# Where the gate row of a diffusion mixer is multiplied, and which slot an eighth v tile takes: one Trainium2 kernel, eight cores

## The chip, the cores and the metric

One Trainium2 chip, all 8 of its cores; each core runs the same program on one of the 8 batch rows and they exchange nothing. The time is the device time of the slowest core in microseconds (us). Engines are named as in the profile: PE (TensorE matmul), PEld (its weight loads), DVE (VectorE), ACT (ScalarE), POOL (GpSimd) and SP, which here only issues DMAs. L912 is line 912 of the kernel before.

## The reference, cut to what matters

```python
sh_x, sc_x, g_x = ada_mod(c[:, None, :], ada_w, ada_b)          # silu(c) @ ada_w + b, split in three
zx = project(x, sh_x, sc_x, norm_g, w_in)                       # rmsnorm, scale and shift, @ w_in
xa_x, ga_x, u_x, v_x, gb_x = split_proj(zx)                     # five blocks of 1024 columns
xc_x = short_conv(xa_x, conv_w, conv_b)                         # width 4
y_l, _, _ = rglru_bidir(xc_x, hf_c, hb_c, *lru_p)               # two scans; start states from the context
y_s = chunk_sgu(gelu(u_x), gelu(v_x), ln_g, ln_b, w_s, b_s)     # v: layer norm, then mixed by w_s
x_new = x + g_x * mixer_out(y_l, ga_x, y_s, gb_x, w_out)        # silu(ga), silu(gb), @ w_out
return rmsnorm(x_new, final_g)
```

Per core there are 2048 latent tokens and 256 context tokens of width 1024. Of the context only the xa block is needed, so that it has no v tile. `g_x` is one row of 1024 numbers, the same for all tokens, and it is used in the last line but one only.

## The kernel before, in words

Each engine has its own hand-written program (`pe_program`, `act_program`, `dve_program`, `pool_program`, `sync_program`); engines wait for each other by semaphores that count up. Nothing reorders the work: an instruction that waits holds everything behind it on its engine.

**The v stage** runs from about 45 to 145 us over nine slots `s_`, one for each pair of 128-token tiles. Slot 4 (`CSLOT`) is the pair of context tiles. In slot `s_` PE transposes the pair of slot `s_`+1 (`pe_tr`, L992) and then multiplies the two v tiles of its own pair (`pe_v`, L912, 32 matmuls); slot 4 has no v tile. ACT squares the tiles for the norm (`act_sq`), writes half of the transposed pair (`act_xm`) and the gelu of v (`act_v`). DVE does, in slot `s_` and in this order: the statistics of the former slot's second v tile (`dve_bn`, L708 to L712), the normalisation of the former slot's first (`dve_vhat`, L718), small sums (`dve_ms`, L723), the other half of the transposed pair (`dve_xm`, L737), two scaled tiles for the next transposes (`dve_xs`, L730), `dve_vhat` of the former second tile, and `dve_bn` of its own first tile. Between `dve_bn` and `dve_vhat`, and between `dve_ms` and `dve_xs`, POOL computes one power for each tile. Two PSUM pairs (2 and 3) take, in turn, the v tiles, one tile `bt` (PE in slot 2, L1032; read by `dve_bt`, L757, in slot 3), and the three tiles of head 0's xa (`pe_xa`, L922, in slots 5, 7 and behind slot 8). A tile's matmuls wait until the tile two before it in this order has been read out.

**The gate row** comes last in the stage: PE waits for 4 MB of `ada_w` that POOL loaded in slot 2 into `adab`, and for the last v tile's gelu, and does 16 matmuls (L1045) of the broadcast silu(c) (`csb`, in the second half of `ystg`) with them into one PSUM pair. ACT waits for them ahead of its first silu of the heads (L568); DVE adds the bias row, loaded into `gxb`, from that pair (L835).

**The heads** h = 0 to 7, 38.3 us each, follow on PE in the order ga, ga, gb, gates between the halves of gb and u (L933, L963), the two mix tiles (`pe_mix`, L949), and the three xa tiles of the next head (L922). Four PSUM pairs go round; `HEAD_ALLOC` lists the tiles in the order in which they are filled, `HEAD_FREE` in the order in which they are read out, and the i-th filled takes the pair of the i-th freed. By this the next head's third xa tile takes the pair of mix tile 0, which `dve_fin` (L701) frees. On DVE a head is: `dve_w` twice (L634), `dve_mix` twice (L694), `dve_fin` twice, nine conv steps (L621), the cast `xcb` (L628), `dve_u` twice (L640), two scans. `dve_fin` waits for a product of POOL (`pool_gg`, L689), which waits for both `dve_w`. POOL also issues the head's weight loads (L306, L309), and in its turns h = 1 to 4 one large load each: in turn 1 four rows of `w_out` blocks into the second half of `W16` (L367), in turns 2 to 4 `w_out` copied to bf16 in DRAM (L370).

**The output stage** (from 473 us) multiplies with `w_out` (L979); DVE scales with `gxb` (L873, L870), adds x (L876) and normalises (L884).

Of the kernel before, what the change touches and what calls it, by code (L numbers as in the profile page):

```python
# [12 lines left out]
T = 2048  # L13
# [21 lines left out]
def build_nc():  # L35
# [33 lines left out]
    with contextlib.ExitStack() as es:  # L69
# [41 lines left out]
        csb = ystg[:, T:T + 1024]  # L111
# [39 lines left out]
        def HEAD_ALLOC(h):  # L151
            g = [("g", h, j) for j in range(12)]
            ga, gb, u, mix = [[(n, h, i) for i in range(2)] for n in ("ga", "gb", "u", "mix")]
            a = [ga[0], ga[1], gb[0], g[0], g[1], gb[1], g[2], g[3], g[4], g[5],
                 g[6], g[7], u[0], g[8], g[9], g[10], u[1], g[11]]
            if h == 7:
                return a + mix
            return a + mix + [("xa", h + 1, i) for i in range(3)]

        def HEAD_FREE(h):  # L160
            g = [("g", h, j) for j in range(12)]
            ga, gb, u, mix = [[(n, h, i) for i in range(2)] for n in ("ga", "gb", "u", "mix")]
            a = [ga[0], ga[1], gb[0], g[0], g[1], g[2], g[3], gb[1], g[4], g[5],
                 g[6], g[7], g[8], u[0], g[9], g[10], g[11], u[1]] + mix
# [9 lines left out]

        fill = []
        nf = 0
        for s_ in range(9):
            mine = [] if s_ == CSLOT else [("v", 2 * xpair(s_), 0), ("v", 2 * xpair(s_) + 1, 0)]
            mine += {2: [("bt", 0, 0)], 5: [("xa", 0, 0)], 7: [("xa", 0, 1)], 8: [("xa", 0, 2), ("gx", 0, 0)]}.get(s_, [])
            for x in mine:  # L180
                fill.append((2 + nf % 2, x))
                nf += 1

        order = []
        freed_order = [("t", 0, 0), ("t", 0, 1), ("xa", 0, 2), ("gx", 0, 0)]
# [55 lines left out]
        def sync_program(e):  # L241
# [28 lines left out]
            e.dma_start(out=gxb[:], in_=bgrep_d[:, :]).then_inc(d_bg, 16)  # L270
# [17 lines left out]
            e.dma_start(out=Yfin[5], in_=yspill_d[5]).then_inc(d_yr, 16)  # L288
            e.wait_ge(v_fin, 16)
# [21 lines left out]
        def pool_program(e):  # L311
# [46 lines left out]
            for h in range(7):  # L358
# [7 lines left out]
                if h == 1:  # L366
                    e.dma_start(out=k3(W16[:, 4096:8192], 1024), in_=woutv[:, 8:12, :]).then_inc(d_wob[0], 16)  # L367
# [160 lines left out]
        def act_program(e):  # L528
# [232 lines left out]
        def dve_program(e):  # L761
# [42 lines left out]
            for s_ in range(9):  # L804
                if s_ >= 1 and s_ - 1 != CSLOT:
# [17 lines left out]
                if s_ >= 1 and s_ - 1 != CSLOT:  # L823
                    dve_vhat(e, 2 * xpair(s_ - 1) + 1)
                if s_ != CSLOT:
                    dve_bn(e, 2 * xpair(s_))
# [5 lines left out]
            e.wait_ge(p_gx, 1)  # L832
            e.wait_ge(d_bg, 16)
# [23 lines left out]
            dve_scan7(e)  # L857
            e.wait_ge(d_fg, 16)
# [85 lines left out]

        def pe_mix(e, h, i):
# [57 lines left out]
        def pe_program(e):  # L1003
# [36 lines left out]
            c = pe_free(e, "gx", 0, 0)  # L1040
            e.wait_ge(d_adg, 16)
            e.wait_ge(v_csb, 8)
            for hf in range(2):
                for k in range(8):
                    i = e.matmul(pslice(c + hf * 512, 512), lhsT=csb[:, k * 128:(k + 1) * 128], rhs=adab[:, k * 1024 + hf * 512:k * 1024 + (hf + 1) * 512],  # L1045
                                 start=(k == 0), stop=(k == 7))
            i.then_inc(p_gx)
            for h in range(8):
# [108 lines left out]
```

## Time and profile before

| | us |
|---|---|
| median of 3 timed runs | 570.24 (569.3 to 570.49) |
| the profiled execution: its own time | 568.19 |
| its span, slowest core (core 0); the eight cores | 566.7; 565.0 to 566.7 |
| busy in the span: PE, DVE, ACT, POOL | 476.7, 437.0, 385.5, 175.5 |
| mean granted TensorE clock, core 0 | 0.972 |

Busy time is summed over stages that have different limits, so that no engine's share says what a change in one stage is worth. The chain of waits tells which engine ended last at each point, the timeline what each engine did and how long it stood idle before, the stretches what clock PE was granted (1.00 is 2.4 GHz, 0.50 is 1.2 GHz).

### The profile page before, as it was taken

How to read it: one execution, taken by the hardware profiler on the slowest of the kernel's cores; microseconds unless marked ns; L12 is line 12 of the kernel's file. 1: busy time of each engine (PE TensorE's matmuls, PEld its weight loads, DVE VectorE, ACT ScalarE, POOL GpSimd, SP SyncE). 2: the span in 40 equal slices, each digit the busy share in tenths (PEclk: the TensorE clock that was granted, in tenths of full speed). 3: DMA queues.
4: the chain of work that ended last, by engine and by line, in shares of the span. 5: the costliest groups of instructions: out<-in, count | busy, mean ns of one | idle time of the engine just before them, and what ended most of it. 6: DMA issues, size and time to landing. Idle time of an engine off the chain costs nothing.

```text
span 566.7 us, 7721 instructions; the slowest of 8 cores (565.0 to 566.7 us)
## 1 busy us (share of the span) xinstructions
PE 476.7 (84%) x2498; PEld 232.8 (41%) x2498; DVE 437.0 (77%) x439; ACT 385.5 (68%) x391; POOL 175.5 (31%) x151
## 2 busy tenths in 40 slices
PE   0135995999999798899888989998889799999992
PEld 0132554554445344344343444543434344444441
DVE  1234798696535998998989989979889688778784
ACT  2446775452389989989899899898998950222211
POOL 0000443211105019339057175190450640110101
PEclk9997898999999999999999989999999899999997
DMA  7999989530334222862944937917210774566642
GB/s 213 305 329 300 265 181 173 102 33 1 29 27 44 22 24 34 103 74 47 106 44 61 113 42 77 100 37 66 20 38 1 227 259 145 186 198 204 193 149 112
DMA packets 56199, 66.38 MB, mean 117 GB/s; under 512 B 40416, under 2 KB 40416, under 8 KB 54752
## 3 DMA queue, kind: packets, MB, share of 16 engines
q0 software_dynamic: 40800, 15.99, 28.4%
q1 hardware_dynamic: 15360, 49.89, 27.0%
q8 instruction: 21, 0.34, 0.3%
q14 instruction: 18, 0.15, 0.1%
HBM read 70.33 MB, written 14.68 MB: 150 GB/s over the span
## 4 chain that ended last, share of the span: by engine, by line
PE 52%; DVE 14%; ACT 12%; issue 11%; DMA 7%; POOL 3%; DVEq 0%; POOLq 0%; ACTq 0%; SPq 0%
PE ps L933 21%; PE ps L979 15%; PE ps L912 6%; DMA V<-ada_w 5%; PE ps L922 4%; PE ps L963 3%; DVE ti L634 3%; POOL gub L689 3%; DMA V<-w_in 2%; ACT ystg L446 2%; ACT a L471 2%; PE ps L992 2%; DVE st L708 2%; DVE xc L621 1%; ACT tr L486 1%
## 5 line engine op out<-in xcount | busy, mean ns | idle before, releaser
L933 PE MATMUL ps<-xmT,wr 128*128 128x512 bf16 x768 | 175.2, 378 | 7.9 <-ACT ti L461 4.2
L933 PEld LDWEIGHTS ps<-xmT,wr 128*128 128x128 bf16 x768 | 73.3, 97 | 100.3 <-issue 17.0
L621 DVE SCALAR_TENSOR_TENSOR xc<-ps,par,xc 128x770 f32<-128x770 f32 x72 | 72.7, 1018 | 11.9 <-ACT xc L416 6.5
L922 PE MATMUL ps<-xmT,wr 128*128 128x388 bf16 x384 | 67.1, 332 | 9.8 <-DVE V L701 9.8
L306 POOL DMA_DIRECT2D wr<-w_in x32 | 29.4, 922 | 137.7 <-PE ps L933 135.2
L912 PE MATMUL ps<-W,xmT 128*128 128x512 bf16 x256 | 61.9, 402 | 11.2 <-ACT W L514 8.9
L922 PEld LDWEIGHTS ps<-xmT,wr 128*128 128x128 bf16 x384 | 37.0, 98 | 37.0 <-issue 13.0
L689 POOL TENSOR_TENSOR gub<-gub,W 128x1024 f32<-128x1024 f32 x16 | 37.5, 2360 | 38.6 <-DVE ti L634 38.6
L634 DVE SCALAR_TENSOR_TENSOR ti<-ti,xc 128x2307 f32<-128x2307 f32 x16 | 40.2, 2548 | 11.1 <-ACT ti L461 11.1
L963 PE MATMUL ps<-xcb,wg 128*128 128x512 bf16 (+1 forms) x160 | 40.2, 357 | 9.6 <-DVE xcb L628 6.7
L640 DVE TENSOR_TENSOR ti<-ti,tr 128x2307 f32<-128x2307 f32 x16 | 40.3, 2553 | 5.5 <-ACT tr L486 5.5
L912 PEld LDWEIGHTS ps<-W,xmT 128*128 128x128 bf16 x256 | 26.0, 103 | 43.9 <-issue 18.9
L611 ACT ACTIVATE gub<-tr 128x1024 f32<-128x1024 f32 x8 | 8.5, 1057 | 47.4 <-DVE tr L876 47.4
L461 ACT ACTIVATE tr<-ps,der 128x1024 f32<-128x1024 f32 (+1 forms) x48 | 40.5, 908 | 0.0
L979 PE MATMUL ps<-xmT,V 128*128 128x512 bf16 x128 | 36.7, 392 | 3.9 <-DMA xmT<-wo 3.0
L461 ACT ACTIVATE ti<-ps,der 128x1024 f32<-128x1024 f32 (+1 forms) x48 | 39.8, 915 | 0.0
L479 ACT ACTIVATE tr<-tr,der 128x2307 f32<-128x2307 f32 x16 | 37.0, 2310 | 1.5
L385 POOL TENSOR_TENSOR st<-st,der 128x1 f32<-128x1 f32 x16 | 8.8, 548 | 94.2 <-DVE st L882 94.2
L471 ACT ACTIVATE a<-tr,der 128x2307 f32<-128x2307 f32 x16 | 36.9, 2306 | 0.1
L649 DVE TENSOR_TENSOR_SCAN ti<-a,ti 128x2048 f32<-128x2048 f32 x8 | 35.9, 4483 | 1.2 <-DVE ti L647 0.5
L424 ACT ACTIVATE gv<-ps 128x1024 f32<-128x1024 f32 x16 | 16.4, 1024 | 27.0 <-PE ps L912 23.2
L486 ACT ACTIVATE tr<-tr 128x2307 f32<-128x2307 f32 x16 | 33.3, 2119 | 0.1
(109 smaller groups left out, 789.3 us busy)
## 6 DMA issues: line engine op xcount, KB each, us to landing
V<-ada_w SPq DMA_DIRECT2D x8, 1024.0 KB, 15.0
xin<-x SPq DMA_DIRECT2D x16, 512.0 KB, 12.5
wr<-w_in POOLq DMA_DIRECT2D x32, 256.0 KB, 7.3
out<-tr SPq DMA_DIRECT2D x16, 512.0 KB, 3.5
V<-w_in SPq DMA_DIRECT2D x4, 1024.0 KB, 14.7
gub<-x SPq DMA_DIRECT2D x8, 512.0 KB, 5.0
a<-x SPq DMA_DIRECT2D x8, 512.0 KB, 5.3
yspill<-ystg SPq DMA_DIRECT2D x12, 256.0 KB, 2.3
```

The source lines that it names most:

```text
L461: e.activation(out=dst[:, c0:c1], in_=pslice(fpair("g", h, j), c1 - c0), func=AF.Tanh, scale=0.5, bias=der[:, hbo + col:hbo + col + 1]).th ...
L471: e.activation(out=a[:, 0:NV], in_=tr[:, 0:NV], func=AF.Exp, scale=der[:, Q_CH + col:Q_CH + col + 1], bias=der[:, Q_CH + col:Q_CH + col + ...
L486: e.activation(out=tr[:, 0:NV], in_=tr[:, 0:NV], func=AF.Sqrt, scale=-0.25, bias=0.25).then_inc(a_sq)
L621: e.scalar_tensor_tensor(out=xcp, in0=src[:, :, tp:tp + 385], scalar=par[:, P_CW + h * 4 + tp:P_CW + h * 4 + tp + 1], in1=xcp, op0=ALU.mul ...
L634: e.scalar_tensor_tensor(out=ti[:, 0:NV], in0=ti[:, 0:NV], scalar=1.0, in1=xc[:, 0:NV], op0=ALU.add, op1=ALU.mult).then_inc(v_w)
L640: e.tensor_tensor(out=ti[:, 0:NV], in0=ti[:, 0:NV], in1=trs[s % 2][:, 0:NV], op=ALU.mult).then_inc(v_u)
L689: e.tensor_tensor(out=gub[:, i * 1024:(i + 1) * 1024], in0=gub[:, i * 1024:(i + 1) * 1024], in1=sp[:, i * 1024:(i + 1) * 1024], op=ALU.mul ...
L912: i = e.matmul(pslice(c + hf * 512, 512), lhsT=xmT[:, k * XP + o:k * XP + o + 128], rhs=W16[:, k * 1024 + hf * 512:k * 1024 + (hf + 1) * 5 ...
L922: m = e.matmul(pslice(c + b * 512, 388), lhsT=wr[:, k * 128:(k + 1) * 128], rhs=xmT[:, k * XP + o:k * XP + o + 388], start=(k == 0), stop= ...
L933: m = e.matmul(pslice(c + b * 512, 512), lhsT=wr[:, slot * 1024 + k * 128:slot * 1024 + (k + 1) * 128], rhs=xmT[:, k * XP + o:k * XP + o + ...
L963: m = e.matmul(pslice(c + q0 - c0, q1 - q0), lhsT=wg2[:, wo:wo + 128], rhs=xcb[:, q0:q1], start=True, stop=True)
L979: m = e.matmul(pslice(c + hf * 512, 512), lhsT=lt, rhs=wo[:, hf * 512:(hf + 1) * 512], start=(first and kc == kcs[0]), stop=(last and kc = ...
```

## The change

It does four things.

1. The gate row's 16 matmuls leave the v stage's end. Eight of them (columns 0 to 511) stand ahead of the mix tiles in head 2, eight (columns 512 to 1023) in head 3, each with a PSUM pair of its own in the round of the heads. Their weights are loaded in two halves of 2 MB into the second half of `W16`, which is free between the v stage and the load of `w_out`: the first by POOL after the last v tile, the second in POOL's turn 2. The load of `w_out` (L367) goes from turn 1 to turn 3. The load of 4 MB in slot 2 is gone, and so is ACT's wait at L568.
2. DVE adds the first half's bias between `dve_w` and `dve_mix` of head 2, copies the second half out of PSUM at the same place in head 3, and adds its bias after the last scan; SP loads that half of the bias late, into `Bt`.
3. v tile 7 goes from slot 3 to slot 4, the context pair's.
4. `bt` goes on PE from slot 2 to slot 4 and on DVE from slot 3 to slot 5. `csb` moves into the half of `gxb` that is free until then.

```diff
-        csb = ystg[:, T:T + 1024]
+        csb = gxb[:, 512:1024].bitcast(BF16)
...
@@ HEAD_ALLOC and HEAD_FREE, ahead of mix @@
+            if h == 2 or h == 3:
+                a = a + [("gx", h, 0)]
...
+        VT = ((0, 1), (2, 3), (4, 5), (6,), (7,), (8, 9), (10, 11), (12, 13), (14, 15))
...
-        freed_order = [("t", 0, 0), ("t", 0, 1), ("xa", 0, 2), ("gx", 0, 0)]
+        freed_order = [("t", 0, 0), ("t", 0, 1), ("v", 15, 0), ("xa", 0, 2)]
...
@@ SP, before the output stage @@
+            e.wait_ge(v_mx, 16)
+            e.dma_start(out=Bt[:, 0:512], in_=bgrep_d[:, 512:1024]).then_inc(d_bg, 16)
...
@@ POOL, v stage @@
-                if s_ == 2:
-                    e.wait_ge(p_mod, 1)
-                    e.dma_start(out=k3(adab[:], 1024), in_=adawv[:, :, 2048:3072]).then_inc(d_adg, 16)
...
             pool_vrs(e, 15)
+            e.wait_ge(p_v, 16)
+            e.dma_start(out=k3(W16[:, 4096:8192], 512), in_=adawv[:, :, 2048:2560]).then_inc(d_adg, 16)
...
@@ POOL, turns of the heads @@
-                if h == 1:
+                if h == 2:
+                    e.wait_ge(p_gx, 1)
+                    e.dma_start(out=k3(W16[:, 4096:8192], 512), in_=adawv[:, :, 2560:3072]).then_inc(d_adg, 16)
+                if h == 3:
+                    e.wait_ge(p_gx, 2)
                     e.dma_start(out=k3(W16[:, 4096:8192], 1024), in_=woutv[:, 8:12, :]).then_inc(d_wob[0], 16)
...
@@ ACT, ahead of head 0 @@
-            e.wait_ge(p_gx, 1)
...
@@ DVE, v stage @@
-                if s_ >= 1 and s_ - 1 != CSLOT:
-                    dve_bn(e, 2 * xpair(s_ - 1) + 1)
-                    dve_vhat(e, 2 * xpair(s_ - 1))
-                if s_ == 3:
+                if s_ >= 1:
+                    if len(VT[s_ - 1]) == 2:
+                        dve_bn(e, VT[s_ - 1][1])
+                    dve_vhat(e, VT[s_ - 1][0])
+                if s_ == 5:
                     dve_bt(e)
...
-            e.tensor_tensor(out=gxb[:], in0=pslice(fpair("gx", 0, 0), 1024), in1=gxb[:], op=ALU.add).then_inc(v_gx)
...
@@ DVE, after the two dve_w @@
+                if h == 2:
+                    e.wait_ge(p_gx, 1)
+                    e.wait_ge(d_bg, 16)
+                    e.tensor_tensor(out=gxb[:, 0:512], in0=pslice(fpair("gx", 2, 0), 512), in1=gxb[:, 0:512], op=ALU.add).then_inc(v_gx)
+                if h == 3:
+                    e.wait_ge(p_gx, 2)
+                    e.tensor_copy(out=gxb[:, 512:1024], in_=pslice(fpair("gx", 3, 0), 512)).then_inc(v_gx)
...
             dve_scan7(e)
+            e.wait_ge(v_gx, 2)
+            e.wait_ge(d_bg, 32)
+            e.tensor_tensor(out=gxb[:, 512:1024], in0=gxb[:, 512:1024], in1=Bt[:, 0:512], op=ALU.add).then_inc(v_gx)
+            e.wait_ge(v_gx, 3)
...
+        def pe_gx(e, h):
+            c = pe_free(e, "gx", h, 0)
+            e.wait_ge(d_adg, 16 * (h - 1))
+            e.wait_ge(v_csb, 8)
+            for k in range(8):
+                i = e.matmul(pslice(c, 512), lhsT=csb[:, k * 128:(k + 1) * 128], rhs=W16[:, 4096 + k * 512:4096 + (k + 1) * 512],
+                             start=(k == 0), stop=(k == 7))
+            i.then_inc(p_gx)
...
@@ PE, v stage: bt @@
-                if s_ == 2:
+                if s_ == 4:
...
@@ PE, end of the v stage: all 16 matmuls @@
-            c = pe_free(e, "gx", 0, 0)
...
@@ PE, heads @@
+                if h == 2 or h == 3:
+                    pe_gx(e, h)
                 pe_mix(e, h, 0)
```

## Rows read from the trace of the kernel before

**Rows 1.** Chain of waits, v stage: start, us, piece that ended last.

```profile
96.66 3.65 PE ps L992 x16
...
107.96 2.63 PE ps L922 x16
110.60 1.75 PE ps L992 x16
...
141.61 3.45 PE ps L1045 x16
```

**Rows 2.** Timeline of PE, v stage: start, busy us, instruction, [idle before, releaser].

```profile
85.75 3.61 PE L912 MATMUL ps<-W,xmT 128*128 128x512 bf16 x16 [0.90 <-DVE Bt L757]
...
96.66 3.65 PE L992 MATMUL ps<-ystg,xs 128*128 128x128 f32 x16 [5.55 <-DVE xs L730]
```

**Rows 3.** Stretches: width; busy PE, PEld, DVE, ACT, POOL; PE clock, DMA share, GB/s.

```profile
96.60:100.30 3.70, 3.64 (x17) 3.56 (x18) 1.21 (x4) 0.31 (x2) 1.06 (x2) 0.50 1.05 224
...
334.00:338.00 4.00, 4.00 (x14) 1.75 (x13) 3.50 (x4) 3.91 (x4) 3.80 (x3) 0.60 0.01 4
```

**Rows 4.** Timeline of DVE, slots 3 to 6 and the end of the v stage.

```profile
80.70 1.29 DVE L708 BATCH_NORM_STATS2 st<-gv 128x6 f32<-128x512 f32 x2
...
82.51 0.81 DVE L718 TENSOR_SCALAR V<-gv,st 128x1024 bf16<-128x1024 f32 x1
83.24 2.15 DVE L757 SCALAR_TENSOR_TENSOR Bt<-ps,par,gub 128x128 f32<-128x128 f32 x8
...
85.43 1.89 DVE L737 TENSOR_SCALAR xmT<-ps,der 128x256 bf16<-128x256 f32 x4
...
95.56 1.41 DVE L730 TENSOR_SCALAR xs<-xin,ystg 128x1024 f32<-128x1024 f32 x2
...
109.24 1.29 DVE L708 BATCH_NORM_STATS2 st<-gv 128x6 f32<-128x512 f32 x2 [1.59 <-ACT gv L424]
...
147.45 0.80 DVE L718 TENSOR_SCALAR V<-gv,st 128x1024 bf16<-128x1024 f32 x1
```

**Rows 5.** Timeline of ACT, start of head 0.

```profile
148.60 1.28 ACT L446 ACT_TABLE_LOAD   x1 [5.90 <-PE ps L933]
...
155.57 1.02 ACT L440 ACTIVATE W<-ps 128x1024 f32<-128x1024 f32 x1 [2.48 <-PE ps L933]
```

**Rows 6.** Timeline of PE, heads 3 and 4.

```profile
285.85 1.06 PE L949 MATMUL ps<-wsTb,V 128*128 128x128 bf16 x16
...
293.78 2.80 PE L922 MATMUL ps<-xmT,wr 128*128 128x388 bf16 x16 [1.60 <-DVE V L701]
...
308.02 1.02 PE L963 MATMUL ps<-xcb,wg 128*128 128x512 bf16 x4 [1.09 <-DVE xcb L628]
...
332.47 4.08 PE L922 MATMUL ps<-xmT,wr 128*128 128x388 bf16 x16 [1.97 <-DVE V L701]
```

**Rows 7.** Timeline of DVE, head 3.

```profile
292.30 1.22 DVE L701 TENSOR_TENSOR V<-ps,gub 128x1024 bf16<-128x1024 f32 x1 [0.34 <-POOL gub L689]
294.61 1.23 DVE L701 TENSOR_TENSOR V<-ps,gub 128x1024 bf16<-128x1024 f32 x1 [1.09 <-POOL gub L689]
```

**Rows 8.** POOL's timeline, turn 2; then DMAs of turns 1, 2: KB, us to landing.

```profile
267.73 1.91 POOL L370 DMA_DIRECT2D wo<-w_out  x1
...
W<-w_out POOLq DMA_DIRECT2D x1, 1024.0 KB, 18.1
...
wo<-w_out POOLq DMA_DIRECT2D x1, 1024.0 KB, 20.8
wr<-w_in POOLq DMA_DIRECT2D x1, 256.0 KB, 12.5
...
wr<-w_in POOLq DMA_DIRECT2D x1, 256.0 KB, 14.2
```

**Rows 9.** Timeline of DVE, output stage.

```profile
481.17 1.22 DVE L873 TENSOR_TENSOR tr<-ps,gxb 128x1024 f32<-128x1024 f32 x1 [0.66 <-PE ps L979]
...
484.66 1.28 DVE L884 SCALAR_TENSOR_TENSOR tr<-tr,st,wr 128x1024 f32<-128x1024 f32 x1 [0.81 <-POOL st L385]
```

More of the change, by code:

```diff
@@ L163, in HEAD_FREE @@
             a = [ga[0], ga[1], gb[0], g[0], g[1], g[2], g[3], gb[1], g[4], g[5],
-                 g[6], g[7], g[8], u[0], g[9], g[10], g[11], u[1]] + mix
+                 g[6], g[7], g[8], u[0], g[9], g[10], g[11], u[1]]
+            if h == 2 or h == 3:
+                a = a + [("gx", h, 0)]
+            a = a + mix
             if h == 7:
@@ L177, in build_nc @@
         for s_ in range(9):
-            mine = [] if s_ == CSLOT else [("v", 2 * xpair(s_), 0), ("v", 2 * xpair(s_) + 1, 0)]
-            mine += {2: [("bt", 0, 0)], 5: [("xa", 0, 0)], 7: [("xa", 0, 1)], 8: [("xa", 0, 2), ("gx", 0, 0)]}.get(s_, [])
+            mine = [("v", n, 0) for n in VT[s_]]
+            mine += {4: [("bt", 0, 0)], 5: [("xa", 0, 0)], 7: [("xa", 0, 1)], 8: [("xa", 0, 2)]}.get(s_, [])
             for x in mine:
@@ L203, in freed_by @@
         def freed_by(kind, h, i):
-            return {"v": (a_gv, h + 1), "bt": (v_bt, 8), "gx": (v_gx, 1), "xa": (v_cv, 9 * h + 3 * i + 3), "u": (a_u, 2 * h + i + 1),
+            return {"v": (a_gv, h + 1), "bt": (v_bt, 8), "gx": (v_gx, h - 1), "xa": (v_cv, 9 * h + 3 * i + 3), "u": (a_u, 2 * h + i + 1),
                     "gb": (a_gb, 2 * h + i + 1), "ga": (a_ga, 2 * h + i + 1), "mix": (v_fin, 2 * h + i + 1), "o": (v_og, h + 1), "pt": (a_pt, h + 1), "g": (a_gate, 12 * h + i + 1)}[kind]
@@ L269, in sync_program @@
                 tile_in(e, t)
-            e.dma_start(out=gxb[:], in_=bgrep_d[:, :]).then_inc(d_bg, 16)
+            e.dma_start(out=gxb[:, 0:512], in_=bgrep_d[:, 0:512]).then_inc(d_bg, 16)
             for h in range(6):
@@ L329, in pool_program @@
             for s_ in range(9):
-                if s_ >= 1 and s_ - 1 != CSLOT:
-                    pool_vrs(e, 2 * xpair(s_ - 1) + 1)
+                if s_ >= 1 and len(VT[s_ - 1]) == 2:
+                    pool_vrs(e, VT[s_ - 1][1])
                 if s_ <= 6:
@@ L334, in pool_program @@
                     pool_rstd(e, 2 * s_ + 5)
-                if s_ != CSLOT:
-                    pool_vrs(e, 2 * xpair(s_))
+                pool_vrs(e, VT[s_][0])
                 if s_ == 1:
@@ L551, in act_program @@
             for s_ in range(9):
-                if s_ >= 1 and s_ - 1 != CSLOT:
-                    act_v(e, 2 * xpair(s_ - 1) + 1)
+                if s_ >= 1 and len(VT[s_ - 1]) == 2:
+                    act_v(e, VT[s_ - 1][1])
                 if s_ == 6:
@@ L563, in act_program @@
                     act_xm(e, s_ + 1)
-                if s_ != CSLOT:
-                    act_v(e, 2 * xpair(s_))
+                act_v(e, VT[s_][0])
             act_v(e, 15)
             act_tap(e, 0, 2)
-            e.wait_ge(p_gx, 1)
             e.wait_ge(v_cst, 4)
@@ L804, in dve_program @@
             for s_ in range(9):
-                if s_ >= 1 and s_ - 1 != CSLOT:
-                    dve_bn(e, 2 * xpair(s_ - 1) + 1)
-                    dve_vhat(e, 2 * xpair(s_ - 1))
-                if s_ == 3:
+                if s_ >= 1:
[3 more added lines that the diff above has]
+                if s_ == 5:
                     dve_bt(e)
@@ L822, in dve_program @@
                     dve_xs(e, 2 * s_ + 5)
[L823 to L826, printed above, removed]
+                if s_ >= 1 and len(VT[s_ - 1]) == 2:
+                    dve_vhat(e, VT[s_ - 1][1])
+                dve_bn(e, VT[s_][0])
             dve_bn(e, 15)
@@ L831, in dve_program @@
             dve_vhat(e, 15)
-            e.wait_ge(p_gx, 1)
-            e.wait_ge(d_bg, 16)
             e.wait_ge(p_v, 16)
-            e.tensor_tensor(out=gxb[:], in0=pslice(fpair("gx", 0, 0), 1024), in1=gxb[:], op=ALU.add).then_inc(v_gx)
             e.wait_ge(v_bt, 8)
@@ L1020, in pe_program @@
                     pe_tr(e, s_ + 1)
-                if s_ != CSLOT:
-                    n = 2 * xpair(s_)
+                for n in VT[s_]:
                     pe_v(e, n, 0)
                     pe_v(e, n, 1).then_inc(p_v)
-                    pe_v(e, n + 1, 0)
-                    pe_v(e, n + 1, 1).then_inc(p_v)
-                if s_ == 2:
+                if s_ == 4:
                     c = pe_free(e, "bt", 0, 0)
@@ L1039, in pe_program @@
             pe_xa(e, 0, 2)
-            c = pe_free(e, "gx", 0, 0)
[L1041 to L1047, printed above, removed]
             for h in range(8):
@@ L1071, in pe_program @@
                     e.wait_ge(v_vh, 16)
+                if h == 2 or h == 3:
+                    pe_gx(e, h)
                 pe_mix(e, h, 0)
```

## The prediction, made before the changed kernel ran

> **What bounds the kernel now.** The stretch that the change touches is read first, in the chain of waits: up to 96 us it runs through DVE, from there on PE without a break of a microsecond or two to the heads; its last piece before head 0's ga is the sixteen gate row matmuls, 3.45 us [rows 1]. So each microsecond by which PE's run begins earlier than 96.66, and each by which it is shorter, moves what is behind it.
>
> The timeline of PE shows why the run begins so late: PE stands idle 5.55 us, waiting for the scaled tiles `xs` of DVE [rows 2]. The stretches show a second price of that: PE then runs at a granted clock of 0.50, the level of 1.2 GHz, and its transposes take 3.65 us where those of a later pair take 1.75 [rows 1, 3]. DVE's timeline says why `xs` is late: slots 3 and 4 hold the work of two v tiles and `bt` ahead of it, and later DVE itself waits, as with 1.59 us for the gelu of v9 [rows 4], since slot 4 brought no v tile. The work is uneven, not too much.
>
> In the heads no engine is busy throughout. A head's round closes over ACT (gelu of u to silu of ga) and PE (gb to u). Beside it PE waits 1.60 us for `dve_fin` before the third xa tile and 1.09 for the cast before the gates [rows 6], and DVE 0.34 and 1.09 for POOL's products [rows 7]. These four waits are the cover for what goes into heads 2 and 3.
>
> **The v stage.** I lay the new order on the trace's clock from 80.70 us, up to where nothing changes. DVE's steps, from one start to the next [rows 4]: `dve_bn` 1.81 us (80.70 to 82.51), `dve_vhat` 0.73 (to 83.24), `bt` with the small sums 2.19 (to 85.43), of which I give the sums 0.12; for `dve_xm` and a pair of `xs` their busy time less the overlap of 0.08 that vhat shows, 1.81 and 1.32.
> - Slot 3, without `bt`: bn of v5 to 82.51, vhat of v4 83.24, sums 83.36, xm 85.17, xs 86.49, vhat of v5 87.22, bn of v6 89.03.
> - Slot 4: with no bn of v7 in front, vhat of v6 must wait for POOL's power, a round trip of 0.81 us [rows 9]: it runs from 89.84 to 90.57; sums 90.69, xm 92.50. `xs` starts at 92.50, before at 95.56: **3.06 us earlier**.
> - PE followed the start of `xs` by 1.10 us (95.56 to 96.66) [rows 2, 4], so its transposes begin at 93.60. The old gap now holds v7, 3.61 us [rows 2], and `bt`, two matmuls against sixteen, an eighth of that. Two gaps are left: 1.9 us ahead of slot 4's transposes (xs at 85.17 plus 1.10, v6 done about 84.4) and 1.6 ahead of slot 5's (`bt` done about 92.0). If the clock stays up, these end at 93.60 + 1.75 = 95.35, before at 100.31: **4.96 us earlier**.
> - Next comes the pair that v9 needs, which `bt` now holds. DVE: xs to 93.82, bn of v7 95.63, 0.81 for POOL, vhat 97.17, `bt` 99.24. PE follows the end of `bt` by 0.36, as before (85.39 to 85.75) [rows 2, 4], at 99.60; v8 has ended at 98.9. V9, 3.45, ends at 103.05; before, xa followed it at 107.96 [rows 1]: **4.9 us earlier**, and from there PE runs as before. DVE keeps pace: behind `bt` sums, xm, xs and bn of v8 end near 104.3, where bn of v9 starts, before at 109.24, 4.9 too.
>
> This term is the uncertain one. If the clock falls as before, it is 3.06. One row speaks for a fall: in head 4 the clock was at a mean of 0.60 in the four us behind a wait of only 1.97 us, while behind that of 1.60 in head 3 the next tile took its 2.80 [rows 3, 6]. The new gaps lie at and between these. I take 4.9, as a fall behind the first gap hits v7, which has a gap behind it, and one behind the second hits v8, which has 0.7 to spare before v9; above, 4.96 bounds it.
>
> By the Trainium skill (TensorE: Matmul & The Clock Gate, Part 1) PE is throttled by default, activity releases the clock and idleness takes it back. By that, a stage with the long gap filled has the full 4.96; by the row of head 4 it may have 3.06.
>
> **The stage's end.** Without the gate row ga follows xa directly: **3.45 us** [rows 1]. What is late next? ACT still waits for vhat of v15, which ended at 148.25 [rows 4] and moves by 4.9, to 143.35. PE's first need of ACT is gb's silu, begun at 155.57 [rows 5], now wanted at 147.2 (8.35 earlier). Table load 1.28 and two silus of 1.02 on ACT end by 146.8: ready, with 0.4 to spare. DVE's add of the row ended long before its next work and gives nothing.
>
> **Heads 2 and 3.** Each gets eight matmuls, half of 3.45: 1.73 us on PE; and on DVE half a pass of 1.22 [rows 9], 0.65 with its fixed part. On PE they stand ahead of mix, and third xa waits 1.60 us anyway: 0.13 is left. On DVE `dve_fin` is 0.65 later less its wait of 0.34, so that the third xa comes 0.3 later; the second fin, with 1.09, not at all [rows 7]. PE's 0.3 falls into its next wait, 1.09 [rows 6]. The second xa takes the pair of the gate row, which DVE frees before PE has done the first. Cost 0; without this cover 1.73 a head.
>
> **DMAs and queues.** The first half has some hundred microseconds. The second is tight: POOL issues it in turn 2, where L370 stood at 267.73, and PE wants it at 285.85, in front of head 3's mix [rows 6, 8]. The nearest row is L367, which also reads 2 MB and writes 1 MB to SBUF, behind the same three loads one turn earlier: 18.1 us, so 285.83; L370, of that size into DRAM, took 20.8 [rows 8]. PE can be late by 1.60 + 1.09 - 1.73 = 1.0 us for nothing. I put 0.2; bounds 0 and 1.7 (2.7 less 1.0). L370's own share behind the loads is at least 9.2 us: the load just ahead of it landed 12.5 after an issue 0.9 earlier, 11.6 [rows 8]. Head 4's weights for gb, behind it with 14.2, come later by about that, some 23 to 28 us after their issue; PE wants them about 28 after it. POOL's own issue, 1.9 us more, goes into its waits for PE.
>
> By the Trainium skill (DMA: Bandwidth & Descriptors, Anatomy of one DMA) a POOL transfer takes 2.0 us plus its bytes over 436 GB/s, an estimate of 4.4 us for 1 MB; by that the half is never late and the 0.2 falls away. The rows measure four times as much, and I hold to them.
>
> **The end.** DVE's late add, 0.65 and a semaphore's 0.17, comes before its first scaling; then DVE waits 0.66 for PE [rows 9], and PE, not DVE, ends last: 0, at most 0.2. SP's late load stands ahead of x loads that are wanted some 15 us later.
>
> **Sum.** 4.9 + 3.45 - 0.2 = 8.15 us. The span of 566.7 becomes 558.5, the profiled execution's 568.19 becomes 560.0. It lies 2.05 under the median of 570.24; from the median, 562.1.
>
> **Rivals.**
> - *The clock falls all the same, or DVE's round trips weigh more:* the first term is 3.06 to 4, the gain 6.3 to 7.3, the time 563 to 564. For it: head 4. Against: the gaps are a third of the old one.
> - *The heads pay for the gate row in full:* 2 x 1.73 cancel the 3.45, 4.9 are left, 565.3. For it: PE has the most busy time. Against: the 1.60 before the third xa tile.
> - *The change only shifts the work:* another limit holds v8 and v9 where they are, and the heads pay: 569 to 570, no change. Against: PE waits for `xs` by name [rows 2].
> - *Slower, by the queue:* POOL's turn 2 now issues two large transfers one behind the other. Served side by side, the half would land with the second, 18.1 plus 9.2 to 18.1; with the middle, 13.7, it is 31.8 us after its issue. PE would wait 13.7 less 1.0 = 12.7, the net is 4.3 slower, 574.5. It decides from a landing some 27.5 us after the issue on. Against it: the load ahead of L370 landed at 11.6, L370 at 20.8 [rows 8], as in a queue served in order.
>
> **How the numbers follow.** Forecast 0.60 (561 to 563); clock 0.17; heads pay 0.12; shift only 0.04; queue 0.05; a larger gain 0.02. The range goes from 560.4 (the upper bounds and a run's spread) to 565.6, which takes in the first two rivals. A difference of 0.2%, 1.1 us, is about what the measurement can tell from no change. Faster 0.90, same 0.04, slower 0.06.
>
> **What would show it.** PE's wait before slot 5's transposes is under 2.5 us, at clock 1.00; head 0's ga begins near 136.7, not 145.06; in heads 2 and 3 the wait before the third xa tile is near 0, and heads stay at 38.3; head 3's eight matmuls wait under 1.5 us for their DMA. I am wrong if any engine has a new wait of over 1 us on the path in head 0, or if heads 2 to 4 are longer than 38.6.

## The result, and the profile after

The changed kernel takes 563.67 us (median of 4 runs, 562.39 to 566.15) beside 570.37 for the kernel before on the same chip. The ratio is 0.9906, 95% interval 0.9883 to 0.9929: 5.4 us faster (4.0 to 6.7). Gains go by the ratios here and below, which leave out executions in the chip's slower state (626.43 us once for the kernel before) where the medians include them. The two medians lie 6.7 apart, at the upper end of the interval. The forecast was 562.1, a gain of 8.15. So the direction is right and the time lies in the range, but by the ratio some 3 us of the gain are missing.

The list of cores (span, mean granted clock) shows at once that they are not missing everywhere:

```profile
core 0: 557.7 us, clock 0.986
core 1: 559.8 us, clock 0.992
core 2: 564.4 us, clock 0.979
core 3: 557.4 us, clock 0.992
...
core 5: 560.7 us, clock 0.975
core 6: 556.9 us, clock 0.985
```

Before, the eight lay between 565.0 and 566.7. Now six of them are at 556.9 to 559.8, one at 560.7, and core 2, which sets the time (its execution took 566.15), at 564.4.

**The v stage.** PE's timeline on core 1, then on core 2, answers to [rows 2] (L1018 is the transposes, L929 the v tiles; in brackets the idle time before and what ended it):

```profile
87.14 1.94 PE L1018 MATMUL ps<-ystg,xs 128*128 128x128 f32 x16 [1.66 <-DVE xs L739]
88.92 3.62 PE L929 MATMUL ps<-W,xmT 128*128 128x512 bf16 x16
...
94.50 1.94 PE L1018 MATMUL ps<-ystg,xs 128*128 128x128 f32 x16 [1.53 <-DVE xs L739]
...
100.61 3.61 PE L929 MATMUL ps<-W,xmT 128*128 128x512 bf16 x16 [0.72 <-DVE Bt L766]
```

```profile
86.10 2.87 PE L1018 MATMUL ps<-ystg,xs 128*128 128x128 f32 x16 [2.30 <-DVE xs L739]
88.75 4.41 PE L929 MATMUL ps<-W,xmT 128*128 128x512 bf16 x16
...
93.44 1.94 PE L1018 MATMUL ps<-ystg,xs 128*128 128x128 f32 x16
...
100.35 3.61 PE L929 MATMUL ps<-W,xmT 128*128 128x512 bf16 x16 [1.51 <-DVE Bt L766]
```

The gap of 5.55 us has become three, as laid out: 1.66, 1.53 and 0.72 on core 1, where the forecast had 1.9, 1.6 and 0.7. On core 2 the first gap is longer (2.30), and behind it the clock is down. The view of stretches on that core (width; busy PE, PEld, DVE, ACT, POOL; PE clock, DMA share, GB/s) shows this place and another, to which we come:

```profile
86.00:90.00 4.00, 3.90 (x19) 3.08 (x20) 2.99 (x7) 2.10 (x6) 0.55 (x1) 0.62 0.58 152
...
283.00:287.00 4.00, 4.00 (x15) 1.79 (x16) 0.34 (x1) 2.66 (x2) 4.00 (x2) 0.50 1.26 137
```

What the fall costs is read on DVE. Its timeline from the statistics of v5 to those of v9 on core 1, then the statistics of v7 and v9 on core 2:

```profile
81.57 1.29 DVE L717 BATCH_NORM_STATS2 st<-gv 128x6 f32<-128x512 f32 x2 [0.15 <-ACT gv L435]
...
90.73 0.81 DVE L727 TENSOR_SCALAR V<-gv,st 128x1024 bf16<-128x1024 f32 x1 [0.80 <-POOL st L419]
...
105.50 1.29 DVE L717 BATCH_NORM_STATS2 st<-gv 128x6 f32<-128x512 f32 x2 [0.24 <-ACT gv L435]
```

```profile
94.44 1.29 DVE L717 BATCH_NORM_STATS2 st<-gv 128x6 f32<-128x512 f32 x2 [0.69 <-ACT gv L435]
...
105.24 1.29 DVE L717 BATCH_NORM_STATS2 st<-gv 128x6 f32<-128x512 f32 x2 [0.23 <-ACT gv L435]
```

From v5 (81.57) to v9 (105.50) core 1 takes 23.93 us; core 2, with v5 at 80.51, takes 24.73. Before, core 0 took 28.54 (80.70 to 109.24, [rows 4]) and the mean of eight cores was 28.32. Four cores of the changed kernel show 23.93 to 23.95 and four 24.72 or 24.73; in the 3.5 us from the start of these transposes the clock was 1.00 on the former and 0.55 to 0.64 on the latter. So the fall costs 0.8 us: a slow v7 has its gelu late, and DVE waits 0.68 or 0.69 for it. The longer gap by itself costs nothing: the transposes begin 5.57 to 5.59 us after the statistics of v5 on all eight cores.

**The stage's end** is as forecast. Head 0's ga begins between 135.30 and 137.71 on the eight cores (136.7 forecast). ACT's timeline on core 0:

```profile
143.03 1.28 ACT L457 ACT_TABLE_LOAD   x1 [5.75 <-DVE V L727]
144.33 1.94 ACT L457 ACTIVATE ystg<-ps 128x1024 bf16<-128x1024 f32 x2
146.71 1.02 ACT L451 ACTIVATE W<-ps 128x1024 f32<-128x1024 f32 x1 [0.44 <-PE ps L950]
```

ACT waits for vhat of v15 and then, 0.44 us, for PE: it was ready in time. PE has no new wait of over 1 us in head 0. It begins gb's silu at 146.71, where [rows 5] had 155.57.

**Heads 2 and 3.** PE on core 2, head 2 and the start of head 3 (L967 is the gate row's eight matmuls):

```profile
248.51 2.80 PE L939 MATMUL ps<-xmT,wr 128*128 128x388 bf16 x16 [0.39 <-DVE V L710]
...
262.24 1.02 PE L989 MATMUL ps<-xcb,wg 128*128 128x512 bf16 x3 [0.58 <-DVE xcb L637]
...
282.98 3.57 PE L967 MATMUL ps<-W,gxb 128*128 128x512 bf16 x8 [4.42 <-DMA W<-ada_w]
```

Head 2's eight matmuls take the wait before the third xa tile from the 1.60 of [rows 6] to 0.39, and the head stays at 38.3 us. Head 3's wait 4.42 us for the second half of their weights. The clock falls (0.50 in the stretch above), they take 3.57 us in place of 1.89, and the head is 43.8 us (ACT's first silu of ga at 261.45 and then 305.27). The chain of waits goes through this transfer:

```profile
260.66 22.08 DMA W<-ada_w
282.73 0.24 issue
282.98 3.57 PE ps L967 x8
```

The DMA view of turn 2 alone on core 2, then on its neighbour core 3 (KB, us from issue to landing):

```profile
W<-ada_w POOLq DMA_DIRECT2D x1, 1024.0 KB, 22.1
```

```profile
W<-ada_w POOLq DMA_DIRECT2D x1, 1024.0 KB, 13.8
```

The same transfer lands after 13.7, 19.8, 22.1, 13.8, 13.9, 19.8, 13.3 and 19.0 us on cores 0 to 7. PE waits for it on cores 1, 2, 5 and 7 alone (2.08, 4.42, 2.14, 1.35), and head 3 is longer than 38.4 us on 1, 2 and 5 alone: 38.9, 43.8, 40.6.

### The profile page after: what moved, and what is told of

It is laid out like the page before. It is cut to its first block, busy times and chain, and to the rows that moved or that the text cites. A ratio compares the mean times of both kernels' runs of the same rounds, so it can differ in the third digit from the quotient of the medians.

```text
span 564.4 us, 7692 instructions; the slowest of 8 cores (556.9 to 564.4 us)
## 1 busy us (share of the span) xinstructions
PE 474.0 (84%) x2456; PEld 232.6 (41%) x2498; DVE 437.2 (77%) x441; ACT 385.1 (68%) x391; POOL 173.8 (31%) x152
## 4 chain that ended last, share of the span: by engine, by line
PE 50%; DVE 14%; ACT 12%; issue 10%; DMA 9%; POOL 4%; DVEq 0%; SPq 0%; POOLq 0%; ACTq 0%
PE ps L950 17%; PE ps L1005 15%; PE ps L929 6%; DMA V<-ada_w 5%; PE ps L939 4%; PE ps L989 4%; DMA W<-ada_w 4%; DVE ti L643 3%; DVE xc L630 2%; POOL gub L698 2%; PE ps L1018 2%; DVE st L717 2%; ACT tr L497 2%; ACT a L482 2%; ACT ti L472 1%
## 5 line engine op out<-in xcount | busy, mean ns | idle before, releaser
L950 PE MATMUL ps<-xmT,wr 128*128 128x512 bf16 x751 | 172.5, 378 | 8.3 <-ACT ti L472 4.2
L939 PE MATMUL ps<-xmT,wr 128*128 128x388 bf16 x384 | 65.8, 328 | 7.0 <-DVE V L710 7.0
L315 POOL DMA_DIRECT2D wr<-w_in x32 | 28.2, 883 | 138.8 <-PE ps L950 136.3
L929 PE MATMUL ps<-W,xmT 128*128 128x512 bf16 x248 | 60.3, 399 | 11.8 <-ACT W L525 8.6
L929 PEld LDWEIGHTS ps<-W,xmT 128*128 128x128 bf16 x256 | 25.9, 102 | 43.2 <-issue 18.2
L1005 PE MATMUL ps<-xmT,V 128*128 128x512 bf16 x119 | 35.2, 394 | 4.0 <-DMA xmT<-wo 2.6
L435 ACT ACTIVATE gv<-ps 128x1024 f32<-128x1024 f32 x16 | 16.3, 1024 | 25.1 <-PE ps L929 24.8
```

Source lines behind the costliest of these rows:

```text
L929: i = e.matmul(pslice(c + hf * 512, 512), lhsT=xmT[:, k * XP + o:k * XP + o + 128], rhs=W16[:, k * 1024 + hf * 512:k * 1024 + (hf + 1) * 5 ...
L939: m = e.matmul(pslice(c + b * 512, 388), lhsT=wr[:, k * 128:(k + 1) * 128], rhs=xmT[:, k * XP + o:k * XP + o + 388], start=(k == 0), stop= ...
L950: m = e.matmul(pslice(c + b * 512, 512), lhsT=wr[:, slot * 1024 + k * 128:slot * 1024 + (k + 1) * 128], rhs=xmT[:, k * XP + o:k * XP + o + ...
L1005: m = e.matmul(pslice(c + hf * 512, 512), lhsT=lt, rhs=wo[:, hf * 512:(hf + 1) * 512], start=(first and kc == kcs[0]), stop=(last and kc = ...
```

## Experiments

Theory A: what is missing is the lateness of the second half of the weights ("the half" from here on) on the core where it is worst. Theory B: the heads pay for the gate row. Beside them stands what the v stage is worth alone. Every run stands beside the kernel before on its own chip, where that has a median of 568.12 to 568.46 us.

**The second half one turn earlier.**

```diff
@@ POOL, turns of the heads @@
-                if h == 2:
-                    e.wait_ge(p_gx, 1)
-                    e.dma_start(out=k3(W16[:, 4096:8192], 512), in_=adawv[:, :, 2560:3072]).then_inc(d_adg, 16)
...
                     load_slice(e, 1, 2048 + (h + 2) * 128, d_ru)
+                if h == 1:
+                    e.wait_ge(p_gx, 1)
+                    e.dma_start(out=k3(W16[:, 4096:8192], 512), in_=adawv[:, :, 2560:3072]).then_inc(d_adg, 16)
                 e.wait_ge(v_w, 2 * h + 4)
```

> The changed kernel, but the second half of the gate row's weights is issued by POOL in turn 1, ahead of its wait for the two dve_w, some 17 us earlier than in turn 2. Theory A (all that the changed kernel fell short of the forecast is the lateness of that load on the slower cores): head 3's eight matmuls wait for no DMA on any core, heads 2 and 3 are 38.3 us long, the median is 559.5 to 561, some 3 us under the changed kernel's 563.67. Theory B (the heads pay for the eight matmuls themselves, whatever the load does): the median stays at 562.5 or more and head 3 is longer than 39 us on every core.

Measured: 560.07 us, ratio 0.9861 (0.9847 to 0.9876), which is 7.9 us under the kernel before. The half lands after 10.8 to 11.4 us on every core. PE on core 2, head 3:

```profile
276.92 1.89 PE L967 MATMUL ps<-W,gxb 128*128 128x512 bf16 x8
278.64 1.06 PE L975 MATMUL ps<-wsTb,V 128*128 128x128 bf16 x16
279.54 8.26 PE L939 MATMUL ps<-xmT,wr 128*128 128x388 bf16 x48
```

No wait ahead of the eight matmuls, none ahead of the third xa tile, and head 3 is 38.3 us with the gate row in it. A holds. This version beats both kernels.

**The second load left out.** Head 3's matmuls read the first half's weights again, so that this kernel leaves half of the gate row out.

```diff
-                if h == 2:
-                    e.wait_ge(p_gx, 1)
-                    e.dma_start(out=k3(W16[:, 4096:8192], 512), in_=adawv[:, :, 2560:3072]).then_inc(d_adg, 16)
...
-            e.wait_ge(d_adg, 16 * (h - 1))
+            e.wait_ge(d_adg, 16)
```

> The changed kernel without the second load: head 3's eight matmuls read the first half's weights again, so that half of the gate row is left out of the computation. Theory A: no wait in head 3, 559.5 to 561, within 0.7 us of the kernel with the early load. If the two large transfers in turn 2 cost something elsewhere too (late weights for gb in head 4), this one is faster than the early load by over 1 us. Theory B: 562.5 or more.

Measured: 560.02 us, 0.9858 (0.9840 to 0.9877). Without the transfer at all it is no faster than with an early one, so nothing else of the transfer costs time that these runs can tell, and B falls: the heads keep their extra matmuls here too.

**The changed kernel again, and the early version again**, each beside other variants:

> The changed kernel itself, on the same chip as its variants. By the theory that its shortfall is the late second half on the slowest core, it is 2 to 4 us over the kernel with the early second half (560.07): 562 to 564.2; landings of the half differ between the cores of a pair again, 13 to 14 us on one and 18 to 22 on the other. Rival: the landing was one execution's accident: all landings under 18 and 560 to 561 us.

> The changed kernel with only the second half's issue moved one turn earlier, once more beside the three others: 560 to 560.5, no wait of PE for it on any core, heads 2 and 3 at 38.33 us.

Measured: 563.70 us, 0.9920 (0.9898 to 0.9942), and 560.32 us, 0.9859 (0.9842 to 0.9876). The difference of the ratios, 0.6%, is 3.5 us. Landings in the first were 14.6, 19.8, 17.3, 17.9, 21.0, 15.9, 12.9 and 20.7 us; other cores are hit, but the pattern is the same. Every run lists the spans of all cores; their means over the runs of each kernel:

| | mean of eight cores | slowest core |
|---|---|---|
| changed again, against before on its chip | 558.8 - 565.7 = -6.9 | 562.2 - 567.2 = -5.0 |
| early version | 557.1 - 564.8 = -7.7 | 558.4 - 566.6 = -8.2 |
| early version again | 557.1 - 564.8 = -7.7 | 558.3 - 566.4 = -8.1 |

The late half costs the average core 0.8 us, and the slowest 3.1 to 3.2, and that one is the time.

**The v stage alone** (the kernel before, with v7 in slot 4 and `bt` two slots later, the gate row where it was):

```diff
+        VT = ((0, 1), (2, 3), (4, 5), (6,), (7,), (8, 9), (10, 11), (12, 13), (14, 15))
...
-            mine += {2: [("bt", 0, 0)], 5: [("xa", 0, 0)], 7: [("xa", 0, 1)], 8: [("xa", 0, 2), ("gx", 0, 0)]}.get(s_, [])
+            mine += {4: [("bt", 0, 0)], 5: [("xa", 0, 0)], 7: [("xa", 0, 1)], 8: [("xa", 0, 2), ("gx", 0, 0)]}.get(s_, [])
...
```

> The kernel before with parts 3 and 4 alone (v tile 7 in the context pair's slot, bt in slots 4 and 5); the gate row stays at the stage's end with its load of 4 MB. Theory A: 4.9 us less than before, 565.0 to 566. If the new DVE order or the clock gives back part of it: 3.06 less, 567.3. If the redistribution does nothing: 570.

Measured: 564.11 us, 0.9929 (0.9917 to 0.9942), 4.0 us. The stretch on DVE from v5 to v9 is 23.94 us on five cores and 24.72 on three.

**The gate row alone, with the half late and with the half early.**

```diff
@@ both runs: the changed kernel with its v tiles and bt where they were before @@
-        VT = ((0, 1), (2, 3), (4, 5), (6,), (7,), (8, 9), (10, 11), (12, 13), (14, 15))
+        VT = ((0, 1), (2, 3), (4, 5), (6, 7), (), (8, 9), (10, 11), (12, 13), (14, 15))
...
-            mine += {4: [("bt", 0, 0)], 5: [("xa", 0, 0)], 7: [("xa", 0, 1)], 8: [("xa", 0, 2)]}.get(s_, [])
+            mine += {2: [("bt", 0, 0)], 5: [("xa", 0, 0)], 7: [("xa", 0, 1)], 8: [("xa", 0, 2)]}.get(s_, [])
...
@@ second run also: the half one turn earlier, by the edit of the early version @@
```

> The changed kernel with v tiles 6 and 7 both in slot 3 and bt in slots 2 and 3, as before: the move of the gate row alone, with its second load where the change has it. Theory A: head 0 starts 3.45 us earlier, and the late load gives back 2 to 4 us on the slowest core: 567.5 to 570. Theory B (heads pay 1.73 each as well): 570.5 to 573.

> The gate row's move alone, as in the run of that part, with its second half issued one turn earlier. Theory: the lateness took from the part alone what it took from the whole; without it the part is worth its 3.45 us on PE and no more: head 3 is 38.3 us on every core, ratio about 0.9930 to 0.9940 (564.3 to 564.8 where the kernel before has 568.3). By what was measured so far, both together 7.9 and the v stage alone 4.0, it should be 3.9, ratio 0.9931. Rival: the two parts help each other (without the earlier v stage the gate row's removal is partly covered): 2 us or less, ratio 0.9965 or above.

Measured: 566.71 us, 0.9969 (0.9949 to 0.9990), with PE waits of 0.36, 2.10 and 1.70 on cores 0, 5 and 7; and 565.16 us, 0.9947 (0.9933 to 0.9962), with none. With the half late the part gains 1.8 us (0.6 to 2.9), a little more than I had expected; with it early it is worth 3.0 us (2.2 to 3.8), where I had expected 3.9 from a difference of other runs. The trace has the size. ACT's second square of slot 5 and its first silu of head 1's ga, core 0, in the v stage's run and then in this one:

```profile
105.75 1.06 ACT L494 ACTIVATE ystg<-xin 128x1024 bf16<-128x1024 f32 x1
...
185.19 1.02 ACT L447 ACTIVATE ystg<-ps 128x1024 bf16<-128x1024 f32 x1
```

```profile
109.74 1.06 ACT L505 ACTIVATE ystg<-xin 128x1024 bf16<-128x1024 f32 x1
...
185.73 1.02 ACT L458 ACTIVATE ystg<-ps 128x1024 bf16<-128x1024 f32 x1
```

79.44 us with the gate row at the stage's end, 75.99 without: 3.45. The eight cores have 79.44 or 79.45 in the kernel before and 75.98 to 76.15 here. Both parts together (7.0) and the early version (7.9 and 8.0) agree within their intervals: that the parts help or hinder each other is not to be seen.

**Why the half is late: the copy behind it, or the loads ahead of it.** First the copies of `w_out` one turn later each, then the half ahead of the three loads of turn 2:

```diff
@@ first @@
-                if 2 <= h <= 4:
-                    k0 = (12, 0, 4)[h - 2]
+                if 3 <= h <= 5:
+                    k0 = (12, 0, 4)[h - 3]
...
```

```diff
@@ second @@
             for h in range(7):
+                if h == 2:
+                    e.wait_ge(p_gx, 1)
+                    e.dma_start(out=k3(W16[:, 4096:8192], 512), in_=adawv[:, :, 2560:3072]).then_inc(d_adg, 16)
                 if h < 6:
                     e.wait_ge(p_gate, 12 * (h + 1))
                     load_wg(e, h + 2)
...
-                if h == 2:
-                    e.wait_ge(p_gx, 1)
-                    e.dma_start(out=k3(W16[:, 4096:8192], 512), in_=adawv[:, :, 2560:3072]).then_inc(d_adg, 16)
```

> The copies of w_out (which wrote DRAM right behind the second half in POOL's turn 2) go one turn later each. Theory C, the half shares the DMA engines with the copy queued behind it: its landing falls to 16 us or less on every core, no PE wait over 0.3 us in head 3, time 560 to 561. Rival D, the half waits its turn behind the three loads ahead of it in turn 2 (wg, xa and ga weights): landings stay at 13 to 22 us, the cores with odd-even partners early keep 1.3 to 4.4 us of wait, and the time stays near the changed kernel's (562.5 to 564).

> The second half is issued first in turn 2, ahead of wg, xa and ga weights, which then come behind it; the copy still follows. Theory D (behind the three loads): the half lands some 5 us or more sooner after the gates of head 2, no PE wait for it in head 3, and the time is 560 to 561 unless the xa weights, now behind the half, make PE wait before head 4's first xa tile. Theory C (shared with the copy): it still lands sooner by the distance of the issue (about 7 to 9 us), so the wait goes too; what tells C from D here is the landing itself: under 11 us by D, still 13 to 20 by C.

Measured: 561.13 us, 0.9868 (0.9848 to 0.9888), landings 12.8 to 17.9, longest PE wait 0.25; and 561.87 us, 0.9878 (0.9858 to 0.9898), landings 9.2 to 12.9, no wait. By the ratios they are 0.4 and 1.0 us over the early version, within the intervals. The DMA view of turn 2 on the latest core of each:

```profile
W<-ada_w POOLq DMA_DIRECT2D x1, 1024.0 KB, 17.9
```

```profile
W<-ada_w POOLq DMA_DIRECT2D x1, 1024.0 KB, 12.9
```

Neither theory's numbers fit alone. Both matter: without the copy behind it the worst landing comes from 21 or 22 to 17.9, ahead of the loads to 12.9 even with the copy. Either is enough: at its place in the changed kernel PE wants the half 17.9 us after its issue, and sooner issued it has longer. The first run also says why the forecast's row misled. In the kernel before, L367 lands between 15.7 (core 2) and 18.1 (core 0, [rows 8]) on the eight cores:

```profile
W<-w_out POOLq DMA_DIRECT2D x1, 1024.0 KB, 15.7
```

In its turn no copy stands behind it. Without a copy behind the half, its latest landing is much the same, 17.9; with the copy it is 22.1 and 21.0.

**DVE's order in slots 4 and 5**, on top of the early version:

```diff
@@ DVE, v stage: bt ahead of vhat of v7, vhat of v6 behind xs of slot 4 @@
                 if s_ == 5:
                     dve_bt(e)
+                    dve_vhat(e, 7)
...
+                if s_ == 4:
+                    dve_vhat(e, 6)
```

> The second half is issued one turn earlier, as in the run before that did only this (560.07 us), and DVE's order in slots 4 and 5 is changed: bt goes ahead of vhat of v7, vhat of v6 behind the scaled tiles of slot 4, so that DVE doesn't wait for POOL's power twice (2 x 0.8 us). Theory: the missing part of the v stage term (4.0 measured alone against 4.9) is DVE's round trips, which delay xs and so make PE's gap long enough for the clock to fall: the scaled tiles of slot 4 come 0.8 us sooner, slot 4's transposes take under 2 us on every core, and the time is 558.5 to 559.2. Rival: the clock falls anyway behind a shorter gap, or v8 and v9 are held by another link: 559.8 to 560.3, no change.

Measured: 560.27 us, 0.9856 (0.9833 to 0.9878), no difference from the early version, where I had expected 558.5 to 559.2. The stage itself got shorter. DVE on core 0, statistics of v5 and of v9:

```profile
79.89 1.29 DVE L717 BATCH_NORM_STATS2 st<-gv 128x6 f32<-128x512 f32 x2
...
102.10 1.29 DVE L717 BATCH_NORM_STATS2 st<-gv 128x6 f32<-128x512 f32 x2
```

22.21 us in place of 23.94 (five cores 22.19 to 22.21; 23.72 to 23.74 on the three where the clock fell behind the first gap after all). Some of that goes at once: from ACT's second square of slot 5 to its first silu of head 0 it is now 37.50 us (105.24 to 142.74) against 36.93 in the early version. What swallows the remaining microsecond isn't settled; the start of v5's statistics differs by more than that between cores and executions (78.18 to 80.72 in the early version), and the slowest core has the time.

**How deep the cover is.** On top of the early version, the eight matmuls of each of the two heads done twice, then four times:

```diff
-            for k in range(8):
+            for k in range(16):
-                i = e.matmul(pslice(c, 512), lhsT=csb[:, k * 128:(k + 1) * 128], rhs=W16[:, 4096 + k * 512:4096 + (k + 1) * 512],
-                             start=(k == 0), stop=(k == 7))
+                i = e.matmul(pslice(c, 512), lhsT=csb[:, (k % 8) * 128:(k % 8 + 1) * 128], rhs=W16[:, 4096 + (k % 8) * 512:4096 + (k % 8 + 1) * 512],
+                             start=(k % 8 == 0), stop=(k % 8 == 7))
```

> The kernel with the early second half, and the eight matmuls of the gate row are done twice in heads 2 and 3 (the second eight write the same result again): 1.72 us more of PE in each. Theory, the cover of the forecast: of the 1.60 and 1.09 us of PE's waits, eight matmuls took most of the first, and 0.38 + 0.59 (head 2) and 0.94 (head 3) are left; so each head is 0.75 to 0.8 us longer than 38.33 and the time 1.5 us over the early kernel's, 561.6. Rival, PE doesn't bound the heads at all there (ACT's or DVE's round has more slack): heads 38.33 again, no change from 560.1.

> The same with the eight matmuls done four times: 5.2 us more of PE in each of heads 2 and 3 than with eight. Theory: beyond the cover of about 1 us each microsecond of PE counts: heads 2 and 3 are 42.3 to 42.5 us, the time 8.4 us over the early kernel's, 568.5. Rival, the cover is deeper (work behind it catches up in the same head): less than 6 us over.

Measured: 560.20 us, 0.9867 (0.9850 to 0.9884), and 566.99 us, 0.9990 (0.9978 to 1.0002). ACT's first silu of heads 2, 3 and 4 on core 0, done twice and then four times:

```profile
222.06 1.94 ACT L457 ACTIVATE ystg<-ps 128x1024 bf16<-128x1024 f32 x2
260.43 1.94 ACT L457 ACTIVATE ystg<-ps 128x1024 bf16<-128x1024 f32 x2
298.92 1.94 ACT L457 ACTIVATE ystg<-ps 128x1024 bf16<-128x1024 f32 x2
```

```profile
220.24 1.94 ACT L457 ACTIVATE ystg<-ps 128x1024 bf16<-128x1024 f32 x2
262.06 1.94 ACT L457 ACTIVATE ystg<-ps 128x1024 bf16<-128x1024 f32 x2
303.98 1.94 ACT L457 ACTIVATE ystg<-ps 128x1024 bf16<-128x1024 f32 x2
```

Twice: 38.37 and 38.49 us, so 1.73 us more of PE in each costs 0.04 and 0.16. My expectation of 0.75 to 0.8 missed. Four times: 41.82 and 41.92, so 5.2 us more costs 3.5 and 3.6, and 1.6 to 1.7 are hidden; the 42.3 to 42.5 of my cover of 1 us missed too. By the ratios this version is 7.4 us over the early one. With the first eight a head hides 3.3 to 3.4 us of PE.

## Why the prediction came out as it did

- **The v stage, 4.9.** Measured 4.0, within the bounds of 3.06 and 4.96. The layout itself was close: 23.6 us forecast from v5 to v9, 23.94 measured. Two things were mis-sized. The step "a fall behind the first gap hits v7, which has a gap behind it" failed: v7's gelu comes late, DVE waits 0.69 for it, and four cores of eight lose 0.8. And core 0, from which I worked, had the stretch at 28.54 where the mean was 28.32. 0.3 of layout, 0.4 of clock (half the cores, 0.8) and 0.2 of base make up the 0.9. The Trainium skill (TensorE: Matmul & The Clock Gate, Part 1) has the clock released by activity and taken back by idleness; by that the long gap's end should have given the full 4.96. In the two runs of the changed kernel the traces agree for the second gap and behind first waits of 1.66 to 1.86 us, where the transposes take 1.94 at a clock of 1.00; behind first waits of 2.15 to 2.51 they take 2.57 to 3.44, at 0.53 to 0.67 in the 3.5 us from their start.
- **The stage's end, 3.45.** Measured 3.45 on the trace, 3.0 (2.2 to 3.8) in time. ACT was ready 0.44 us ahead of PE, where I had 0.4.
- **Heads 2 and 3, 0.** Right, with a cover deeper than I counted. I named PE's waits for `dve_fin` and the cast, 2.7 us. There is a third in each head, 0.38 us for ACT's silu of ga (263.64 on core 2), and the doubled matmuls use up all three. Together they are 3.1 as listed. From the first xa tile to the matmuls behind that third wait core 0 takes 20.95 us in both heads of the early version and 19.39 and 19.27 with the matmuls doubled, so that the 1.6 to 1.7 of the second eight lie in this stretch.
- **The second half's lateness, 0.2 with bounds 0 and 1.7.** This is the term that failed. The time from issue to PE's need was right (17.9 us measured, 18.1 forecast), and so was what PE would wait for. The landing was not: it was taken from L367, in whose turn no copy stands behind, and held because a queue seemed to be served in order, by which a copy issued behind the half costs it nothing. That step failed, as far as the profiled executions show (two with the copy behind, one without): with it the latest landings are 22.1 and 21.0, without it 17.9, beside L367's 18.1. Reading L367 on every core would not have warned, as core 0's is the latest of the eight; L370's 18.6 to 21.3 in turn 2 comes nearer. Whether it is the core's own copy or its neighbour's that delays the half, or whether its rows of 512 elements (L367 has 1024) take part, no run separates. On the earlier core of each pair the copy behind made no such difference (the last section). The price per microsecond was wrong as well: behind a wait of over 2 us the clock fell on two cores of three, so that on core 2 a wait of 4.42 us, 1.68 of slower matmuls and 0.85 of slower mix became 5.5 us of head 3, with a cover of about 1.5, not 1.0. Core 1, whose wait of 2.08 was not followed by a fall, paid 0.6; core 5, 2.14 and a fall, 2.3. In time it is 3.5 us by the two ratios, twice the upper bound.
- **The end, 0.** Right: from the last head's first silu to the end of the span it is 144.2 us on average over the cores, before 144.3. No core's PE waits for head 4's weights either.
- **The sum.** 4.0 + 3.45 - 3.5 is about 4.0, measured 5.4 and, in the second comparison, 4.5 (3.3 to 5.8); the first is 1.4 more, with the sum at the edge of its interval (4.0 to 6.7), and that difference is not explained. That the time lies in the range is in part luck: the range took in the first two rivals, which have only 0.9 of the shortfall, and the second comparison's 4.5, taken from 570.24, would give 565.7, at its edge.
- **The rivals.** The time fell where the first rival had put it, at 563 to 564, but the v stage has only 0.9 of the shortfall. "The heads pay" fell with the runs without the late load. The queue served side by side was half right: with the copy behind it the half's worst landing is 3 to 4 us later, but no landing came near the 27.5 from which it would have turned the sign. Of what I listed as showing me wrong, one came true: head 3 longer than 38.6 us, on three cores.

## What to carry to other kernels

- A landing read from another turn holds for what is queued around it there. L367 had no copy behind it, and its 18.1, the worst of eight cores, became 22.1. A transfer that is wanted about as late as it lands gets a turn's margin when that is free, and its landing is read on every core afterwards, as the worst core sets the time. Here the margin was free, and 3.5 us came back.
- A wait of PE can cost more than its length, as the clock may fall behind it (core 2: 4.42 us of wait, 5.5 of head); put the bound at the wait plus the work behind it at half the clock, less the cover.
- Cover is counted over the whole round: every wait of the engine up to where the round closes takes part, not only the next two.

## What the runs showed of the hardware

The landing goes with which core of a pair issues first. For cores 0/1, 2/3, 4/5 and 6/7, the time by which one core issues the second half behind the other, and the landing of the earlier and of the later one, each from its own issue (from POOL's timelines and the DMA views):

| kernel | later by, us | landing, earlier core | landing, later core |
|---|---|---|---|
| changed | 1.67, 1.58, 1.24, 1.46 | 13.7, 13.8, 13.9, 13.3 | 19.8, 22.1, 19.8, 19.0 |
| changed again | 0.90, 0.14, 0.87, 1.54 | 14.6, 17.9, 15.9, 12.9 | 19.8, 17.3, 21.0, 20.7 |
| copy one turn later | 1.59, 0.89, 0.40, 1.58 | 13.0, 14.2, 16.7, 12.8 | 17.7, 17.9, 17.0, 17.4 |
| gate row alone, half late | 1.03, 0.50, 0.63, 3.63 | 14.1, 17.5, 15.9, 12.7 | 18.0, 17.0, 19.8, 19.4 |
| ahead of the three loads | 2.21, 1.82, 1.23, 1.49 | 9.2, 9.6, 11.0, 10.0 | 12.8, 12.9, 12.9, 12.6 |
| early | 0.87, 1.64, 1.22, 0.66 | 11.3, 10.8, 10.9, 11.3 | 10.8, 10.8, 10.8, 11.4 |

In the changed kernel lags of 0.87 to 1.67 us went with landings 5 to 8 us later, and a lag of 0.14 did not. Ahead of the three loads the difference is 2 to 4 us. With the early issue, some 16 us ahead of the three loads and 18 ahead of the copy, there is none. No run changed the lag by itself, so this is a pattern and not a cause that was shown. The Trainium skill (HBM Reference, Specifications) has the two cores of a pair share one memory's bandwidth, which could be where they meet; no run here shows what is shared. The Trainium skill (DMA: Bandwidth & Descriptors, Anatomy of one DMA) would have the megabyte land in an estimated 4.4 us; the runs of the changed kernel and the early one measured 10.8 to 22.1.
